# Expert tables read by unit and by row: 104 tokens by rows in the up and 80 in the down projection, and eight up units loaded early

## The diff under test

Rows take 104 tokens of the up table instead of 88 and 80 of the down table instead of 88. So the dense up matmuls are 152 columns wide instead of 168 and the dense down matmuls 176 (352 with the low part) instead of 168 (336). The 24 tokens whose up products come from rows and whose down projection is dense get their gated products scattered into the one-hot matrices (`scatter`). Row passes before the down stage go from 100 to 108; 76 are left for the down stage, as before. Up units used before the selection ends: 50 instead of 46. Eight later up units (56, 64, ... 112) are loaded, one behind every third ring load from unit 4 on, into buffers that the down stage uses later (the halves of its weights and activations); the other 120 use the ring. Seven of the eight down buffers are free as before, the eighth after the last up unit.

```diff
-N_EARLY = 46
-ND = 168
-LAST_ROWS = 8
-LAST_PARTS = 128 // LAST_ROWS
+BEFOREHAND = (56, 64, 72, 80, 88, 96, 104, 112)
+BEHIND_UNIT = 4, 3
+N_EARLY = 50
+DU = 152
+DV = 176
+GROUPS = ((152, 8), (160, 16), (176, 16), (192, 32), (224, 32))
...
+    with nc.sbuf_tensor("empty_until_down", [128, 4096 + 2 * NHL * CUT], F32) as spare:
...
-    DEEP = (128 * ND, OFF_GB + 1024, OFF_HN, OFF_HN + 1024)
+    DEEP = (OFF_GB + 1024, OFF_HN, OFF_HN + 1024, 24576)
+    in_ring = [u for u in range(128) if u not in BEFOREHAND]
+    n_ring = first_u + len(in_ring)
+    assert first_u % NRAW == 0 and n_ring % NRAW == 0 and in_ring[-NRAW:] == [124, 125, 126, 127]
     def raw_place(i):
         m = i - first_v
         turn, k = divmod(m, NDEEP)
+        if i < first_u:
+            return OFF_RING + (i % NRAW) * UNIT, ring_in[i % NRAW], i // NRAW + 1, i - NRAW
         if m < 0:
-            return OFF_RING + (i % NRAW) * UNIT, ring_in[i % NRAW], i // NRAW + 1, i - NRAW
-        if k < NDEEP - NRAW:
+            n = in_ring.index(i - first_u)
+            before = first_u + in_ring[n - NRAW] if n >= NRAW else first_u + n - NRAW
+            return OFF_RING + (n % NRAW) * UNIT, ring_in[n % NRAW], (first_u + n) // NRAW + 1, before
+        if k < 3:
             return DEEP[k], deep_in[k], turn + 1, i - NDEEP if turn else None
-        r = (first_v + k) % NRAW
-        loaded = (first_v - 1 - r) // NRAW + 1
-        return OFF_RING + r * UNIT, ring_in[r], loaded + turn + 1, i - NDEEP if turn else first_v - NRAW + k % NRAW
+        if k == 7:
+            return DEEP[3], deep_in[3], turn + 1, i - NDEEP if turn else first_v - 1
+        r = (first_v + k - 3) % NRAW
+        loaded = n_ring // NRAW
+        return OFF_RING + r * UNIT, ring_in[r], loaded + turn + 1, i - NDEEP if turn else first_v - NRAW + k - 3
+    def beforehand(i):
+        return BEFOREHAND.index(i - first_u) if i - first_u in BEFOREHAND else None
     def raw(i):
+        if beforehand(i) is not None:
+            return spare[:, UNIT * beforehand(i):UNIT * beforehand(i) + UNIT]
         o = raw_place(i)[0]
         return ar[:, o:o + plan[i][2]]
     def raw_in(i):
+        if beforehand(i) is not None:
+            return beforehand_in[beforehand(i)], 16
...
-    X = V(0, 128, ND)
+    X = V(0, 128, DV)
     hT5 = V(20480, 8, 256)
     QP, SCO = 28672, 24576
-    hU = V(SCO, 8, ND)
-    row_h = [V(SCO + 2048, 1024), V(SCO + 3072, 1024), V(22528, 1024), V(23552, 1024)]
+    hU = V(SCO, 8, DU)
...
-    ROW_FIRST = (0, 32, 64, 80, 80 + LAST_ROWS)
-    ROW_SUMS = {(24, 0): (0, LAST_ROWS + 16), (48, 0): (1, LAST_ROWS + 48), (60, 0): (2, LAST_ROWS)}
...
-    passes = [("u", p) for p in range(N_ROWS)] + [("v", p) for p in range(N_ROWS)]
+    row_at = V(OFF_SM + SML["mixg"][0], 112)[:, 0:N_ROWS]
+    row_wide = sm("cmask")
+    part_own = {16: sm("bones")[:, 0:8], 8: sm("bones")[:, 24:40]}
+    part_sum = {32: sm("i32"), 16: sm("bones")[:, 8:24], 8: sm("bones")[:, 40:48]}
+    PART_AT = (12288, 8192, 11264)
+    part_h = {g: V(PART_AT[i], 8, 128) for i, g in enumerate(SMALL)}
+    part_pick = {g: V(9728 + 128 * i, 128) for i, g in enumerate(SMALL)}
+    part_bank = {g: (7, 5, 4)[i] for i, g in enumerate(SMALL)}
+    H_ORDER = [g for g in range(N_GROUPS) if GROUPS[g][1] == 32] + SMALL
+    N_H = 2 * N_GROUPS
+    N_H_FIRST = 6
+    passes = [("u", p) for p in range(N_ROWS)]
+    passes += [("v", p) for g in DOWN for p in range(ROW_FIRST[g], ROW_FIRST[g + 1])]
     nth = {x: n for n, x in enumerate(passes)}
-    N_PASS, N_FIRST, N_BETWEEN, N_LATE, N_ONES = len(passes), 16, 23, 100, 3
+    N_PASS, N_FIRST, N_BETWEEN, N_LATE, N_ONES = len(passes), 16, 23, 108, 3
...
+    SUMS_AT = {g: sum(GROUPS[f][1] for f in DOWN if GROUPS[f][0] < GROUPS[g][0]) for g in DOWN}
+    ROW_SUMS = {}
+    for g in DOWN[:-1]:
+        ROW_SUMS[min(62, 4 + 64 * (last_pass("v", g) + 1 - N_LATE) // (N_PASS - N_LATE)), 0] = g
...
     def one_hot_by(s, k):
+        if s >= DU // 4:
+            return "pool" if k in (1, 2) else "vector"
...
+        scatter = {GROUPS[g][0] // 4: g for g in SHARED}
...
+                    if s in scatter:
+                        yield "scatter", scatter[s]
...
+                continue
+            n, later = divmod(i - first_u - BEHIND_UNIT[0], BEHIND_UNIT[1])
+            if later == 0 and 0 <= n < len(BEFOREHAND):
+                if n == 0:
+                    e.wait_ge(w_used.sem, end["peer_wq"])
+                early = first_u + BEFOREHAND[n]
+                e.dma_start(raw(early), plan[early][1]).then_inc(beforehand_in[n], 16)
...
-                ins = mm(pb(j % 2, 2, ND)[:, m, :], w[:, k, :], src[:, k, 0:ND], k == 0, k == 7)
+                ins = mm(pb(j % 2, 2, DU)[:, m, :], w[:, k, :], src[:, k, 0:DU], k == 0, k == 7)
...
+        def scatter(g):
+            first, n = GROUPS[g]
+            bank[6].take(e, "scatter", g)
+            e.wait_ge(*rows_v["wide", g])
+            mm(pb(6, 512)[:, 0:n], row_wide, part_sum[n], True, True).then_inc(*mm_done("scatter", g))
...
-                            mm(pb(k, 2, ND), h[:, cols], both_parts[:, m, :, 0:ND], first, False)
-                            ins = mm(pb(k, 2, ND)[:, 0, :], l[:, cols], hi[:, m, 0:ND], False, False)
+                            mm(pb(k, 2, DV), h[:, cols], both_parts[:, m, :, 0:DV], first, False)
+                            ins = mm(pb(k, 2, DV)[:, 0, :], l[:, cols], hi[:, m, 0:DV], False, False)
...
-            ts(ob[:, 0, :], iota, ibT[:, n:n + 1], gT[:, n:n + 1], ALU.is_equal, ALU.mult).then_inc(*ones_v("a_and_b", s))
+            if s >= DU // 4:
+                e.wait_ge(*bank[6]["scatter", shared_group(s)])
+            for k in range(4):
+                if one_hot_by(s, k) == "vector":
+                    ins = ts(ob[:, k, :], iota, ibT[:, n + k:n + k + 1], gT[:, n + k:n + k + 1], ALU.is_equal, ALU.mult)
+            ins.then_inc(*ones_v("a_and_b", s))
...
+        def scatter(g):
+            first, n = GROUPS[g]
+            own = slice(ROW_FIRST[g], ROW_FIRST[g + 1])
+            e.wait_ge(*bent["rows", g])
+            tt(row_a[:, own], row_a[:, own], row_g[:, own], ALU.mult).then_inc(*rows_v("gated", g))
+            e.wait_ge(*rows_v["gated", g])
+            if g != SHARED[0]:
+                e.wait_ge(*mm_done["scatter", SHARED[SHARED.index(g) - 1]])
+            parts = 128 // n
+            tt(row_wide.rearrange("p (a b) -> p a b", a=parts), B(row_a[:, own].unsqueeze(1), [128, parts, n]),
+               B(part_own[n].unsqueeze(2), [128, parts, n]), ALU.mult).then_inc(*rows_v("wide", g))
+            e.wait_ge(*mm_done["scatter", g])
+            e.tensor_copy(gT[:, first:first + n], pb(6, 512)[:, 0:n]).then_inc(bank[6].sem, 1)
         def empty_gates(s, cols):
+            if s >= DU // 4:
+                return
...
+                if s >= DU // 4:
+                    bk = 2 + s % 4
+                    e.wait_ge(*mm_done["spread", s])
+                    copy(X[:, :, 4 * s:4 * s + 4], pb(bk, 4, 128).rearrange("p t b -> p b t")).then_inc(bank[bk].sem, 1)
```

More of the change, by code:

```diff
@@ L146, in build_in @@
     ar = ctx.enter_context(nc.sbuf_tensor("arena", [128, WORDS], F32))
+    with nc.sbuf_tensor("empty_until_down", [128, 4096 + 2 * NHL * CUT], F32) as spare:
+        pass
     act_hl = ctx.enter_context(nc.sbuf_tensor("act_hi_lo", [128, 4096], F32R))
@@ L162, in build_in @@
     ring_in = [sem(f"ring_in{i}") for i in range(NRAW)]
+    beforehand_in = [sem(f"beforehand_in{i}") for i in range(len(BEFOREHAND))]
     deep_in = [sem(f"deep_in{i}") for i in range(NDEEP - NRAW)]
@@ L538, in build_in @@
+    SMALL = [g for g in range(N_GROUPS) if GROUPS[g][1] < 32]
+    H_AT = [SCO + 3072, SCO + 2048, 22528, 23552, OFF_GB + 1024][:N_GROUPS][::-1]
+    row_h = [V(o, 1024) for o in H_AT]
     row_acc, row_out = row_h, V(0, 8, 256)
-    ROW_FIRST = (0, 32, 64, 80, 80 + LAST_ROWS)
-    ROW_SUMS = {(24, 0): (0, LAST_ROWS + 16), (48, 0): (1, LAST_ROWS + 48), (60, 0): (2, LAST_ROWS)}
-    N_ROWS = ROW_FIRST[4]
+    ROW_FIRST = [sum(n for _, n in GROUPS[:g]) for g in range(N_GROUPS + 1)]
+    N_ROWS = ROW_FIRST[N_GROUPS]
@@ L550, in build_in @@
+    N_H_FIRST = 6
+    passes = [("u", p) for p in range(N_ROWS)]
+    passes += [("v", p) for g in DOWN for p in range(ROW_FIRST[g], ROW_FIRST[g + 1])]
     nth = {x: n for n, x in enumerate(passes)}
-    N_PASS, N_FIRST, N_BETWEEN, N_LATE, N_ONES = len(passes), 16, 23, 100, 3
+    N_PASS, N_FIRST, N_BETWEEN, N_LATE, N_ONES = len(passes), 16, 23, 108, 3
     U_COPY = N_EARLY + 4
     def row_group(p):
-        return sum(p >= f for f in ROW_FIRST[1:4])
-    row_bank = (6, 7, 2, 3, 4, 5, 6, 7)
+        return sum(p >= f for f in ROW_FIRST[1:N_GROUPS])
@@ L559, in row_slot, with last_pass, shared_group @@
+    def last_pass(kind, g):
+        return nth[kind, ROW_FIRST[g + 1] - 1]
+    def shared_group(s):
+        return next(g for g in SHARED if GROUPS[g][0] <= 4 * s < GROUPS[g][0] + GROUPS[g][1])
```

(77 more changed lines are left out.)

101 lines of the change are left out of this document (41 added, 60 removed).

## The computation

```python
def peer_ffn(h, wq, keys, u_tab, v_tab):          # h: 256 tokens x 1024
    q = (ht @ wq).reshape(t, 8, 2, 128)
    sa = jnp.einsum('thd,hnd->thn', q[:, :, 0], keys[0])
    sb = jnp.einsum('thd,hnd->thn', q[:, :, 1], keys[1])
    va, ia = lax.top_k(sa, 16)
    vb, ib = lax.top_k(sb, 16)
    ...                                           # the 16 best sums of 256
    g = jax.nn.softmax(top, axis=-1)
    u = u_tab[eidx]                               # 128 rows for each token
    v = v_tab[eidx]
    a = jax.nn.gelu(jnp.einsum('thkd,td->thk', u, ht))
    return jnp.einsum('thk,thkd->td', g * a, v)
```

## Where the time went without the edit

| | |
|---|---|
| time, median of three | 1412.62 us (1412.59 to 1413.1) |
| span of the profiled execution | 1415.1 us (the executions timed took 1413.1, 1412.62 and 1412.59 us) |
| TensorE busy | 1379.8 us, 98% |
| VectorE busy | 1136.0 us, 80% |
| ScalarE busy | 772.5 us, 55% |
| GpSimd busy | 466.9 us, 33% |
| DMA | 371.78 MB, mean 263 GB/s |

### Profiler output for the unedited kernel

One profiled execution on the slowest core, in us unless ns is written; L12 is line 12 of the kernel. 1 busy time (PEld: TensorE's weight loads), 2 busy tenths in 40 slices (PEclk: granted clock), 3 DMA queues, 4 the chain that ended last, 5 costly groups with the idle time before them and its releaser, 6 DMA issues.

```text
span 1415.1 us, 28156 instructions
## 1 busy us (share of the span) xinstructions
PE 1379.8 (98%) x10837; PEld 1284.1 (91%) x10837; DVE 1136.0 (80%) x2313; ACT 772.5 (55%) x1574; POOL 466.9 (33%) x436
## 2 busy tenths in 40 slices
PE   9899999998999999999999999999999899999998
PEld 7678998877889998888899999999999899999998
DVE  5776996787768889877667899577677699999997
ACT  6875886853355455577464301343333366666665
POOL 7800001000200000001100033688878448568671
PEclk9999999999999999999999999999999999999999
DMA  7305554652369899843444599999999999999994
GB/s 270 96 17 187 178 168 147 194 179 63 128 210 352 308 333 344 298 161 105 125 134 140 173 352 366 388 383 385 365 360 355 381 365 397 401 374 389 401 380 158
DMA packets 102579, 371.78 MB, mean 263 GB/s; under 512 B 11424, under 2 KB 11568, under 8 KB 102320
## 3 DMA queue, kind: packets, MB, share of 16 engines
q1 hardware_dynamic: 68096, 245.71, 49.2%
q0 software_dynamic: 26576, 97.02, 18.2%
q10 hardware_dynamic: 7776, 27.27, 5.3%
HBM read 368.90 MB, written 1.05 MB: 261 GB/s over the span
## 4 chain that ended last, share of the span: by engine, by line
PE 68%; DVE 11%; DMA 8%; POOL 6%; ACT 3%; issue 3%; SPq 0%; DVEq 0%; ACTq 0%
PE ps L668 66%; DMA arena<-in_u_rows,arena 6%; DVE arena L1423 4%; POOL arena L3281 3%; POOL arena L3270 3%; DVE arena L2206 2%; DVE w_lo L1423 2%; ACT arena L2350 1%; DMA arena<-in_v_rows,arena 1%; ACT w_hi L2353 1%; PE ps L886 1%; DMA arena<-in_peer_v 1%; PE ps L1013 0%; ACT arena L2353 0%; DVE arena L1426 0%
## 5 line engine op out<-in xcount | busy, mean ns | idle before, releaser
L2353 ACT ACTIVATE w_hi<-arena 128x512 fp32r<-128x512 f32 x680 | 422.1, 626 | 273.8 <-PE ps L668 259.1
L1423 DVE TENSOR_TENSOR w_lo<-arena,w_hi 128x512 fp32r<-128x512 f32 x680 | 453.4, 687 | 137.9 <-ACT w_hi L2353 135.1
L668 PE MATMUL ps<-act_hi_lo,w_hi 128*128 128x256 f32 (+1 forms) x2496 | 547.7, 313 | 5.6 <-DVE w_lo L1423 2.1
L668 PE MATMUL ps<-arena 128*128 128x168 f32 (+7 forms) x4798 | 471.4, 279 | 14.6 <-ACT arena L2350 3.9
L668 PEld LDWEIGHTS ps<-arena 128*128 128x128 f32 (+3 forms) x4798 | 442.6, 166 | 38.5 <-issue 17.4
L668 PE MATMUL ps<-act_hi_lo,w_lo 128*128 128x168 f32 (+1 forms) x1760 | 456.8, 260 | 0.1
L668 PEld LDWEIGHTS ps<-act_hi_lo,w_hi 128*128 128x128 f32 x2496 | 422.0, 190 | 10.8 <-ACT w_hi L2353 4.6
L668 PEld LDWEIGHTS ps<-act_hi_lo,w_lo 128*128 128x128 f32 x1760 | 337.8, 192 | 0.2 <-issue 0.2
L668 PE MATMUL ps<-w_hi,act_hi_lo 128*128 128x512 f32 (+2 forms) x960 | 300.5, 389 | 7.5 <-DVE w_lo L1423 3.1
L3270 POOL DMA_INDIRECT arena<-in_v_rows,arena x88 | 188.2, 2138 | 109.3 <-DVE arena L1429 104.2
L668 PEld LDWEIGHTS ps<-w_hi,act_hi_lo 128*128 128x128 f32 x960 | 179.3, 188 | 48.7 <-issue 9.9
(11 more groups left out here) (106 smaller groups left out, 722.4 us busy)
## 6 DMA issues: line engine op xcount, KB each, us to landing
arena<-in_w_ff SPq DMA_DIRECT2D x128, 512.0 KB, 4.1
arena<-in_peer_u SPq DMA_DIRECT2D x128, 512.0 KB, 6.6
arena<-in_peer_v SPq DMA_DIRECT2D x128, 512.0 KB, 6.5
arena<-in_w_ada ACTq DMA_DIRECT2D x48, 512.0 KB, 6.3
arena<-in_w_glu SPq DMA_DIRECT2D x16, 512.0 KB, 4.2
arena<-in_peer_wq SPq DMA_DIRECT2D x16, 512.0 KB, 3.6
arena<-in_w_in SPq DMA_DIRECT2D x12, 512.0 KB, 4.6
arena<-in_w_conv SPq DMA_DIRECT2D x12, 512.0 KB, 4.0
```

The source lines that it names most:

```text
L668: return e.matmul(o, l, r, start=start, stop=stop)
L1423: return e.tensor_tensor(o, a, b, op)
L2353: return e.activation(o, a, ACT.Copy)
```

## A guess before measuring

Transfers were taken to bound the expert layer from 820 us on, with TensorE nearly full beside them. Transfers -3, TensorE -2 and down stage +2 us summed to -3 us, 1409.6 us; predicted 1409.5 us, range 1400 to 1417 us.

## Measured

New time over old: 1.0215, so slower.

The changed kernel takes 1444.97 us (1442.52 to 1448.25) against 1412.86 us for the kernel before on the same chip: ratio 1.0215, 95% interval 1.0188 to 1.0242. The forecast was 1409.5 us. Its profiled execution took 1447.24 us, with a span of 1445.4 us.

A forecast was written before the change was run, and what follows sets the result against it.

The forecast's parts named there:

- transfers bound the expert layer from 820 us on: Expert layer: DMA share 1.01 at 820 us and 1.00 at 380 GB/s from 900 to 1050 us, taken as the limit.
- the eight early units: Eight up units loaded in the stretch before 820 us, where the DMA share leaves room: -11 us.
- the eight extra passes: Row passes: 16 up passes added, 8 down passes removed, net +8 or +11 us of transfers.
- The sum: Whole kernel: -3 us transfers, -2 us TensorE, +2 us down stage, giving -3 us, 1409.6 us.
- The price of a pass: Transfers: a unit or a pass is 0.524 MB, at 380 GB/s 1.38 us.
- TensorE's saving: Up matmuls: 16 of 168 columns fewer, about 20 us behind the selection; full transfers let only an estimated 2 us through.
- the 27 us of narrower up matmuls: TensorE: 1024 up matmuls lose 16 of 168 columns, an estimated 27 us of streaming at the full clock.
- The 2 us it was to win back in the gaps: TensorE, 1050 to 1130 us: of the 6 us it idles, an estimated 2 us may come back.
- The down stage: Same 76 passes and 128 units, wider matmuls mostly hidden by VectorE: +2 us.
- TensorE's up to 10 us: Down stage: 24 more columns in each 504 cost TensorE up to 10 us, mostly hidden by VectorE at 255 of 260 us.
- The other side: Four gathers in flight don't keep up with 85 up-stage passes; down stage pays wider matmuls fully: 1419 us; slower had 0.25.
- the likely case: Whole kernel: 1409.5 us, range 1400 to 1417 us; faster by over 0.2% had chance 0.50.

The follow-up runs named there:

- the loop freed: Changed kernel without early loads, with eight gather slots instead of four and 19 one-hots moved from GpSimd to ScalarE: 1414.43 us, ratio 0.9974.

## Review

### Why the prediction was wrong

**The main cause, outright.** The kernel took 1444.97 instead of 1412.86 us, and 20.5 of the 30.3 us by which the profile grew lie in the up stage (246.3 to 266.8 us). The change puts 85 instead of 77 row passes into this stage, and the stage goes by the loop of those passes: GpSimd issues a gather, it lands 7.5 to 8 us later at the median, VectorE uses it, and only then may GpSimd issue the gather four passes on, behind its one-hots in program order. VectorE, stopped at a pass, holds back gate products, ScalarE then holds back a PSUM bank, and TensorE stops for up to 5 us at a time. The changed kernel without its early loads took 1441.8 us (1.0164 of the kernel before on that chip); with eight gathers in flight and 19 one-hots moved from GpSimd to ScalarE, and the same passes, widths and bytes, it took 1414.4 us (0.9974), the stage 236.6 instead of 268.2 us. Either step alone gave only 7 us of the stage. TensorE's waits in the up stage come to 27.5 us in the changed kernel and to 4.5 us in the kernel before.

**That transfers bound the expert layer from 820 us on was the step that failed.** The prediction took a DMA share of 1.00 at 380 GB/s as a limit and let the eight early units (-11 us) pay for the eight extra passes (+11 us). The measured facts are against it: the up stage took 266.8 and 269.0 us with the early loads and 268.2 and 269.5 us without them, and side by side on one chip both versions took 1443.0 us; in the changed kernel the share fell to 0.93 and 347 GB/s; and with the loop freed the transfers moved 400 GB/s from 900 to 1115 us. The profile before already had 20 us at 396 GB/s, with a share of 1.01. A share near 1.00 stood beside 380 as well as beside 400 GB/s, so it did not tell that the bytes set the pace. From the landing times (6.9 us for a unit, 8 us for a gather) and their number, an estimated 5.3 transfers were under way in the mean in the kernel before, of eight that the slots allow, and 8.3 of twelve in the freed one.

**The sum.** It was -3 us for the transfers, -2 us for TensorE and +2 us for the down stage. Measured are +20.5 us in the up stage and +6.8 us ahead of it, where the first two should have come as a gain, and +3.0 us in the down stage.

**The price of a pass.** Counted as bytes it was 1.38 us. Eight more passes ahead of the down stage, alone in the kernel before, made its up stage 11.4 us longer, which looks like the same price. With eight slots and a relieved GpSimd they cost 0.8 us. So the agreement with 8 times 1.38 us was chance; that one experiment alone would have seemed to confirm the wrong cause.

**TensorE's saving.** That the 27 us of narrower up matmuls would not come through was right, but in the changed kernel not for the reason given, which was full transfers. The kernel before had TensorE busy 149.3 of 150 us in this stage; made narrower, it waits (135.6 of 150). Without early loads, four more units given to it there did not lengthen the stage (267.5 against 268.2 us). The 2 us it was to win back in the gaps became some 14 us of new gaps. Even with the loop freed the narrower matmuls brought nothing: 1414.4 us, against 1413.4 and 1412.1 us at 168 columns, with the transfers at 400 GB/s. What held that kernel is not shown; four unit loads fewer in its up stage took 2.7 us off, which is within the scatter of a stage.

**The clock.** The stops have a second price. TensorE stood still for 4.64 us and started again at 989.08 us; the windows around that stop (the third value from the right is the granted clock):

```profile
984.00:989.00 5.00, 0.44 (x4) 0.25 (x3) 3.00 (x8) 1.29 (x5) 4.52 (x4) 0.84 1.00 400
989.00:994.00 5.00, 4.92 (x19) 4.95 (x20) 4.21 (x8) 1.62 (x5) 4.22 (x4) 0.50 0.85 279
995.00:1000.00 5.00, 5.00 (x42) 5.00 (x41) 5.00 (x11) 2.69 (x8) 5.00 (x2) 1.00 0.87 315
```

Behind the stop TensorE ran at half its clock for 5 us, with 19 matmuls where it has 42 at the full clock. The Trainium skill, in "TensorE: Matmul & The Clock Gate", Part 1, names two levels, 1.2 and 2.4 GHz; the 0.50 and the 1.00 here agree with it. Over these 20 us (980 to 1000) the mean was 0.83, and 0.92 to 0.96 over the stage, against 0.96 to 1.00 before. For the 1748 matmuls of the up stage TensorE was busy 238.3 us in the changed kernel, at a mean of 0.94, and 225.7 us with the loop freed, at 1.00. That is some 12 us more for the same matmuls; how much of it the stage lost, beside the waits, is not shown.

**The down stage** came as forecast in size: +2 us were forecast, +3.0 us measured. Over all runs it took 286.9 to 288.7 us at 168 columns and 289.7 to 291.7 us at 176. The reason given, that TensorE's up to 10 us are mostly hidden behind a full VectorE, is not shown: with eight passes moved out of the stage in the kernel before, VectorE was busy there for 270.9 instead of 276.5 us, and the stage lost only 1.8 us.

**The other side** had been named with its mechanism, four gathers in flight that don't keep up with 85 passes, but priced at 1419 us and kept outside the likely case. It happened, at 1445 us. What was mis-sized is the loop: the passes not only lag, they also hold up TensorE, ScalarE and GpSimd.

**The late start.** The up stage began 6.8 us later than before, and 4.7 of them lay ahead of the first gather (819.2 against 814.5 us). The early loads have a part in it. Side by side on one chip the stage began at 884.9 us with them and at 881.5 us without; with the split of before it began at 885.0 us with them and at 880.1 us without. All kernels with four slots and no early loads began it between 880.1 and 883.8 us, all with the eight early loads between 884.9 and 888.7 us. How they delay it is not shown, and whatever they cost came back later: both versions took 1443.0 us. Issuing them sooner was no test of it, since the first of them then held back the ring loads behind it and TensorE stood 5.0 us for its first unit.

**What stays open in the up stage.** At 85 passes it took 257.7 us with 168 columns and the old code but 268.2 us with 152 columns and the new. Leaving the scatter out took 2.7 us of that. The rest was not taken apart: candidates are two more spread matmul groups, and the one-hots of the last six groups, which GpSimd and VectorE make alone. So eight more passes by themselves, as measured in the kernel before, account for 11.4 of the 20.5 us, and the other 9 us are not traced to one part of the change. With the loop freed there was no such difference: 236.6 us with 152 columns, 238.6 us with 168 and the same 85 passes.

### What to carry to other kernels

Before a share of 1.00 is taken as a limit, ask what would move if the load fell: where transfers are issued by a loop of few slots, the loop can keep them busy and still be the one that sets the pace, and making the compute beside it cheaper only makes it wait. Count the loop's turns in the stage, the landing time, the slots, and everything that stands in program order between two issues; then relieve all its limits at once, since here each alone gave 7 us and both 32 us. The freed memory of this change was worth more as gather slots than as early loads, once GpSimd was relieved too: with four more slots and four early loads the kernel took 0.9968 (0.9946 to 0.9989) of the time before. When an experiment moves a load forward, look also at what stands behind it in the same queue.

### What was unexpected of the hardware

With eight gathers under way and GpSimd relieved, the landing time of a gather rose to a median of 14 us, against 7.8 us with up to four, and the stage was shorter by 31.6 us. The row of the kernel with eight slots and the moved one-hots, 900 to 1115 us:

```profile
DMA to landing us min/median/max: 6.7/14.0/18.0
```

Here the longer landing was no loss, since enough gathers were in flight: the transfers went from 361 to 400 GB/s, more than the 380 GB/s that had looked like their ceiling.
